# Moving sums of squares, a weight's low part and residual steps between engines ahead of a gate projection, in a two-block fp32 kernel

### What is the reference?

```python
def hybrid_layer(x, p_i, ...):
    ...
    mix = jnp.concatenate([y_ssd, y_sc], axis=-1) @ w_out      # the mixer: 2048 -> 1024
    x = x + rmsnorm(mix, norm_post)                            # sum of squares over features, residual
    gate = jax.nn.sigmoid(x @ w_ple_gate)                      # the gate projection: 1024 -> 1024
    return x + gate * (p_i @ w_ple_proj)
```

### What was edited?

It does four things. (1) The additions of the squares 9, 10 and 11 go from POOL to DVE; squares 0 and 8, which ACT wrote straight into `acc_a`, now go through the square buffer, and DVE copies them. (2) The low part of the gate's weight slot 1 goes from POOL to DVE. (3) The order is changed on three engines: DVE does residuals 3 to 7 before the block sums of C12, ACT writes the gate weight's high parts behind residual 7 and the squares 12 and 13, and POOL makes the low part of slot 0 behind the low parts 3 to 7 of x. (4) PE makes the sums and spreads at earlier steps: in the mixer after k = 4 and 2 in place of 5 and 4, in the gate after n = 5 and 11 in place of 9 and 14.

```diff
@@ POOL
         first_low(2)
-        square_added(9)
-        square_added(10)
         o_rest(27)
-        square_added(11)
+        for k in range(3, KT):
+            first_low(k)
         pool.wait_ge(o_prod, O_PROD + 25)
         rest(0, S_GATE + 1)
-        pool.wait_ge(o_prod, O_PROD + 27)
-        rest(1, S_GATE + 2)
-        for k in range(3, KT):
-            first_low(k)
@@ ACT
         def square_of(name, q):
             n = {"C11": 0, "C22": 8, "C12": 12}[name] + q
             act.wait_ge(o_add, O_ADD + {"C11": 0, "C22": 4, "C12": 8}[name] + q + 1)
-            if n % KT == 0:
-                act.wait_ge(o_prod, O_PROD + 14)
-                if n:
-                    act.wait_ge(o_acc, O_ACC + n)
-                A(acc_a[:, cols(n // KT)], o_block(name, q), ACT.Square).then_inc(o_acc, 1)
-            else:
-                if n >= 2:
-                    act.wait_ge(o_acc, O_ACC + n - 1)
-                A(o_square(n), o_block(name, q), ACT.Square).then_inc(o_sq, 1)
+            if n >= 2:
+                act.wait_ge(o_acc, O_ACC + n - 1)
+            A(o_square(n), o_block(name, q), ACT.Square).then_inc(o_sq, 1)
...
+        o_high(24)
+        o_high(25)
+        residual_high(0)
+        residual_high(1)
+        o_high(26)
+        residual_high(2)
+        o_high(27)
+        square_of("C22", 0)
+        square_of("C22", 1)
+        residual_high(3)
+        residual_high(4)
+        square_of("C22", 2)
+        residual_high(5)
+        residual_high(6)
+        square_of("C22", 3)
+        residual_high(7)
+        square_of("C12", 0)
+        square_of("C12", 1)
+        act.wait_ge(w_loaded[0], 16 * (S_GATE // 2 + 1))
+        act.wait_ge(o_prod, O_PROD + 25)
+        act.wait_ge(w_hi_done, S_GATE)
+        A(w_hi[:, 0, :], w_raw[:, 0, :], ACT.Copy).then_inc(w_hi_done, 1)
...
-        o_high(24)
-        square_of("C22", 0)
-        o_high(25)
-        residual_high(0)
-        residual_high(1)
-        o_high(26)
-        square_of("C22", 1)
-        square_of("C22", 2)
-        residual_high(2)
-        o_high(27)
-        square_of("C22", 3)
-        square_of("C12", 0)
-        act.wait_ge(w_loaded[0], 16 * (S_GATE // 2 + 1))
-        act.wait_ge(o_prod, O_PROD + 25)
-        act.wait_ge(w_hi_done, S_GATE)
-        A(w_hi[:, 0, :], w_raw[:, 0, :], ACT.Copy).then_inc(w_hi_done, 1)
-        residual_high(3)
-        square_of("C12", 1)
         weight_high(S_GATE)
-        residual_high(4)
         square_of("C12", 2)
-        residual_high(5)
         square_of("C12", 3)
-        residual_high(6)
-        residual_high(7)
@@ DVE
         def square_sum(n):
             c = cols(n // KT)
-            dve.wait_ge(o_sq, O_SQ + n - n // KT)
-            dve.wait_ge(o_acc, O_ACC + n)
-            TT(out=acc_a[:, c], in0=acc_a[:, c], in1=o_square(n), op=ALU.add).then_inc(o_acc, 1)
+            dve.wait_ge(o_sq, O_SQ + n + 1)
+            if n % KT == 0:
+                dve.wait_ge(o_prod, O_PROD + 14)
+                nc.vector.tensor_copy(acc_a[:, c], o_square(n)).then_inc(o_acc, 1)
+            else:
+                dve.wait_ge(o_acc, O_ACC + n)
+                TT(out=acc_a[:, c], in0=acc_a[:, c], in1=o_square(n), op=ALU.add).then_inc(o_acc, 1)
...
-        for n in range(1, 4):
+        for n in range(4):
             square_sum(n)
...
+        def weight_low(S):
+
+            dve.wait_ge(w_hi_done, S + 2)
+            dve.wait_ge(w_split, S + 1)
+            TT(out=w_lo[:, 1, :], in0=w_raw[:, 1, :], in1=w_hi[:, 1, :].bitcast(f32), op=ALU.subtract).then_inc(w_split, 1)
...
         residual(1)
         weight_sum(26)
         block_sum("C22", 1)
+        residual(2)
+        weight_sum(27)
         block_sum("C22", 2)
-        residual(2)
         block_sum("C22", 3)
-        weight_sum(27)
+        square_sum(8)
+        square_sum(9)
+        residual(3)
+        residual(4)
+        square_sum(10)
+        residual(5)
+        residual(6)
+        square_sum(11)
+        residual(7)
         block_sum("C12", 0)
-        residual(3)
+        square_sum(12)
         block_sum("C12", 1)
-        residual(4)
-        square_sum(12)
         square_sum(13)
         block_sum("C12", 2)
-        residual(5)
+        weight_low(S_GATE)
         square_sum(14)
         block_sum("C12", 3)
-        residual(6)
         square_sum(15)
-        residual(7)
         half_scale(1, 5)
@@ PE
-        mixer_tile(21, between=lambda k: mixer_sums(0, (o_acc, O_ACC + KT)) if k == 5 else None)
-        mixer_tile(22, between=lambda k: mixer_spread(0) if k == 4 else None)
+        mixer_tile(21, between=lambda k: mixer_sums(0, (o_acc, O_ACC + KT)) if k == 4 else None)
+        mixer_tile(22, between=lambda k: mixer_spread(0) if k == 2 else None)
...
         def in_gate(n):
-            if n == 9:
+            if n == 5:
                 mixer_sums(1, (o_acc, O_ACC + 2 * KT))
-            if n == 14:
+            if n == 11:
                 mixer_spread(1)
```

More of the change, by code:

```diff
@@ L1072, in first_low @@
                                     op=ALU.subtract).then_inc(half_lo, 1)
[L1074 to L1078, removed]
         for g in range(4):
```

### What does the profiler show before the change?

The page is one execution under the profiler, slowest core; times in us unless marked ns, Lnnn a source line. Parts: engine busy times, 40 slices in busy tenths (PEclk is TensorE's granted clock), DMA queues, the critical chain, the costliest instruction groups (busy, mean ns, idle before and its releaser), DMA issues.

```text
span 2387.7 us, 33055 instructions
## 1 busy us (share of the span) xinstructions
PE 2301.6 (96%) x12210; PEld 1862.0 (78%) x12210; DVE 1676.0 (70%) x2174; ACT 934.1 (39%) x1465; POOL 1182.2 (50%) x699
## 2 busy tenths in 40 slices
PE   7999999999989999999999999999999999999996
PEld 5787777778867776778778778888777888788885
DVE  6657878876797748435776776556787666776788
ACT  4455464442343323463423323222363333334344
POOL 4355667663535735445233333344365455566664
PEclk9999999999999999999999999999999999999998
DMA  5323333337245352343122222221135444844221
GB/s 215 132 99 117 125 127 111 123 128 265 71 177 203 107 158 85 128 137 127 41 67 79 83 66 79 84 88 64 60 123 181 151 154 164 330 177 172 93 107 71
DMA packets 135853, 302.58 MB, mean 127 GB/s; under 512 B 14113, under 2 KB 49953, under 8 KB 131122
## 3 DMA queue, kind: packets, MB, share of 16 engines
q1 hardware_dynamic: 102432, 247.39, 29.7%
q10 hardware_dynamic: 33298, 53.56, 6.9%
HBM read 222.21 MB, written 78.72 MB: 126 GB/s over the span
## 4 chain that ended last, share of the span: by engine, by line
PE 45%; DVE 8%; issue 3%; DMA 2%; ACT 2%; POOL 1%; DVEq 0%; SPq 0%; ACTq 0%
PE pt L4181 15%; PE pt L3634 11%; PE wk L4181 6%; PE wk L4008 4%; PE pt L4008 3%; DMA eb<-o_d 1%; PE wk L4192 1%; PE wk L4093 1%; DVE darg L3169 1%; PE pt L3650 1%; DVE eb L3251 1%; PE wk L4127 1%; PE wk L4131 1%; PE wk L4126 1%; DMA xs0f<-fx_d 1%
## 5 line engine op out<-in xcount | busy, mean ns | idle before, releaser
L977 POOL TENSOR_TENSOR w_hi<-w_raw,ones 128x1024 fp32r<-128x1024 f32 x54 | 106.1, 1966 | 438.2 <-PE pt L3634 397.5
L981 POOL TENSOR_TENSOR w_lo<-w_raw,w_hi 128x1024 fp32r<-128x1024 f32 x65 | 176.3, 2714 | 73.3 <-ACT w_hi L1282 65.7
L1151 POOL TENSOR_TENSOR wr_l<-raw,wr_h 128x512 fp32r<-128x512 f32 x80 | 136.6, 1713 | 83.4 <-ACT wr_h L2095 83.4
L1024 POOL TENSOR_TENSOR xl<-sraw,xh 128x512 fp32r<-128x512 f32 x80 | 137.6, 1730 | 80.8 <-ACT xh L1352 80.8
L3634 PE MATMUL pt<-h,w_hi 128*128 128x512 f32 x512 | 168.1, 409 | 0.0
L3634 PE MATMUL pt<-l,w_hi 128*128 128x512 f32 x512 | 158.5, 391 | 0.0
L3634 PE MATMUL pt<-h,w_lo 128*128 128x512 f32 x512 | 158.3, 390 | 0.0
L1121 POOL TENSOR_TENSOR l<-kq,h 128x512 fp32r<-128x512 f32 x64 | 89.2, 1405 | 103.0 <-ACT h L1777 103.0
L1151 POOL TENSOR_TENSOR wr_l<-fraw,wr_h 128x512 fp32r<-128x512 f32 x60 | 80.2, 1339 | 91.4 <-ACT wr_h L2095 91.4
L3634 PEld LDWEIGHTS pt<-l,w_hi 128*128 128x128 f32 x512 | 96.1, 188 | 20.9
L3634 PEld LDWEIGHTS pt<-h,w_lo 128*128 128x128 f32 x512 | 96.1, 188 | 20.9
(11 more groups left out here) (777 smaller groups left out, 7018.3 us busy)
## 6 DMA issues: line engine op xcount, KB each, us to landing
w_raw<-ws_d SPq DMA_DIRECT2D x94, 512.0 KB, 3.5
fx_d<-stg SPq DMA_DIRECT2D x106, 256.0 KB, 2.8
sraw<-ws_d SPq DMA_DIRECT2D x32, 512.0 KB, 5.8
fraw<-ws_d SPq DMA_DIRECT2D x32, 512.0 KB, 5.0
raw<-ws_d SPq DMA_DIRECT2D x32, 512.0 KB, 9.0
kq<-ws_d SPq DMA_DIRECT2D x14, 1024.0 KB, 5.5
xs0f<-fx_d SPq DMA_DIRECT2D x10, 1024.0 KB, 4.8
xs1f<-fx_d SPq DMA_DIRECT2D x9, 1024.0 KB, 4.9
```

The costliest lines, as they stand in the source:

```text
L977: nc.gpsimd.tensor_tensor(out=w_hi[:, u, :], in0=w_raw[:, u, :], in1=zeros, op=ALU.add).then_inc(w_hi_done, 1)
L981: nc.gpsimd.tensor_tensor(out=w_lo[:, u, :], in0=w_raw[:, u, :], in1=w_hi[:, u, :].bitcast(f32), op=ALU.subtract).then_inc(w_split, 1)
L1024: nc.gpsimd.tensor_tensor(out=lo, in0=sc_factor(n, SC_ORDER[i]), in1=hi.bitcast(f32), op=ALU.subtract).then_inc(sw_lo, 1)
L1151: nc.gpsimd.tensor_tensor(out=low, in0=src, in1=high.bitcast(f32), op=ALU.subtract).then_inc(wl_done, 1)
```

### How fast was the old version?

| what | us |
|---|---|
| median of 3 runs | 2384.33 |
| lowest and highest | 2381.81, 2389.41 |
| the profiled execution, its own time | 2389.41 |
| its span in the profile | 2387.7 |
| PE busy | 2301.6 (96%) |
| DVE busy | 1676.0 (70%) |
| ACT busy | 934.1 (39%) |
| POOL busy | 1182.2 (50%) |

### What was expected?

PE was taken to bound the kernel. Earlier steps with operands ready would gain 2.2 us, but slot 0's late weight split idles PE 6 us and brings the spread 3.8 us later: 2388 us, range 2381 to 2393.

### Did it help?

Slower: a run takes 0.59% more time than it did.

| | before | after |
|---|---|---|
| median | 2384.18 us of 6 runs | 2398.42 us of 6 runs |
| lowest, highest | 2381.71, 2389.41 | 2390.99, 2403.67 |
| span in the profile | 2387.7 | 2397.4 |
| PE busy, POOL busy | 2301.6, 1182.2 | 2302.7, 1168.5 |

The changed kernel is slower: ratio 1.0059, 95% interval 1.0038 to 1.0081. PE does the same work, and it stands longer. That is 12.7 us, where the medians are 14.2 apart. Call this stretch the hand-over.

A forecast was written before the change was run, and what follows sets the result against it.

The forecast's parts named there:

- no change: The outcome of a kernel time within 0.3%, given a chance of 0.74, against 0.08 for faster and 0.18 for slower.
- the place and the chain: At the gate's start PE idles 6 us for slot 0's low part, whose high part follows residual 7 and squares 12, 13.
- when DVE gets to C12's second block sum: On DVE before the gate: block sums, square additions and residuals, 12.9 us, plus some 0.8 of waiting, end at 794.0.
- waiting for ACT's squares: On DVE, up to the block sum of C12's second tile: some 0.8 us of waiting for ACT's square.
- five squares: On DVE, up to the block sum of C12's second tile: five square additions taking 0.7 us in total.
- The last weight sum: On DVE: it ended at 781.5 before; with two block sums now behind it, about 780.3 was expected.
- its unfavourable case: DVE's steps stretch as its last weight sum did (2.19 us), adding some 4 us more, to 2393 us.
- the six gate steps ahead of the sums: On PE in the gate: a step is 0.68 us, and the sums come six steps after the late start, at 802.2.
- The end of slot 0's low part: ACT's square (0.6), the high part (1.05) and POOL's low part (2.41) end at about 798.1 us.
- the spread: On PE in the gate: it comes at 807.1 us, 3.8 us later than before, and what hangs on it moves along.
- a second chain: DVE has the last square at about 802.2 us, when PE comes to the gate's sums.

### Why was the prediction wrong: the mechanism was right, two of its terms were too small and the clock had none?

The prediction said 2388 us, with a range of 2381 to 2393 and 0.74 for no change; the kernel takes 2398.42 us, slower than before by a ratio of 1.0059 (1.0038 to 1.0081).

**The main cause.** The new order puts the block sums and squares of C12 behind residuals 3 to 7 on DVE. ACT makes the high part of the gate's weight slot 0 behind the second of these squares, POOL makes the low part from it, and PE can't start the gate without it: PE idled 12.90 us where it had run on. With this order alone, put into the kernel before, the stretch from the end of the mixer to the end of the gate's first pair of tiles grew by 9.1 us (29.1 to 38.2) and the kernel took 2394.88 us, ratio 1.0053 (1.0031 to 1.0075). With the old order put back into the changed kernel, and all else kept, the stretch fell from 41.8 to 33.4 us and the kernel took 2391.59 us. The rest, 4.3 us, stays with the work moved to DVE and the earlier steps together; the earlier steps alone added 0.7 us to the stretch. By the medians 8.5 us stay, with an interval of 4.5 to 13.3.

The order needs the moved work to cost this much. With the order alone PE waited 7.02 us at the gate's start, and with the whole change 12.90. The rows of DVE say where the other 5.9 us come from. Between the end of its last weight sum and the end of C12's second block sum DVE took 14.8 us with the order alone (781.05 to 795.82) and 20.3 with the whole change (781.10 to 801.43). The squares 8 to 11, which the change put on DVE in this span, took 5.61 us of passes and 2.95 of waits there; with the order alone DVE instead stood 2.99 us for POOL to add square 11. The difference is 5.6 us, and so is that of the two spans.

**Right: the place and the chain.** The prediction said that PE would idle 6 us at the gate's start for the low part of slot 0, whose high part ACT makes behind its square of C12's second tile. The trace shows that wait, with POOL's low part as its releaser, at twice the length.

**Wrong: when DVE gets to C12's second block sum.** The prediction put its end at 794.0 us; it came at 801.43, 7.4 us later. Two terms of the sum were too small. First, it counted 0.8 us of waiting for ACT's squares; DVE waited 0.51, 1.22, 1.22 and 0.70 us, 3.65 in all. The two waits of 1.22 come from ACT's own order: the squares 10 and 11 stand behind the high parts of residuals 4 and 6, so DVE ends a residual, ACT converts it, only then squares, and DVE stands for both. Second, it took 0.7 us for each of five squares; they took 2.21, 0.69, 1.37, 1.34 and 1.26 us, 6.87 for 3.5. All but the one of 0.69 us ran beside POOL. DVE's copy of square 8 began at 782.82, while POOL was in a pass from 782.34 to 784.75, and ended at 785.03; the same copy of square 0, undisturbed, took 0.42 us. The last weight sum also ended 0.8 us later than forecast (781.10 for 780.3). Above the forecast these are 2.85, 3.4 and 0.8 us, 7.05 of the 7.4.

The stretching was in the profile before: there two additions of squares took 3.59 us together (787.83 to 791.42), the first of them beside a pass of POOL from 787.67 to 790.08, and the last weight sum took 2.19 us. The prediction had kept it for its unfavourable case and priced that at 4 us.

**Wrong: the clock.** No term stood for PE's clock. In the wait the granted clock fell from 1.00 to 0.50, the 1.2 GHz level, and the six gate steps ahead of the sums took 5.77 us for the 4.1 forecast, 1.7 us more. The end of slot 0's low part, forecast for 798.1 us, came at 805.83 (7.7 us), and with the 1.7 the spread, forecast for 807.1, came at 816.68. The Trainium skill, page "TensorE: Matmul & The Clock Gate", section "What's actually happening", says that idling puts the array back to 1.2 GHz. The trace agrees for this wait of 12.90 us: the matmuls behind it began 0.43 us apart, against 0.23 us at the upper level.

**Wrong: nothing was set down ahead of the gate.** The prediction starts from the kernel before at the gate, and has no term for the mixer. There PE took 76.3 us for a part of the mixer that took 74.2, with a wait of 1.76 us for the first half's last square and one of 0.94 us for a block sum.

**Right, but worth more than it said: a second chain.** The prediction said that DVE would have the last square at about the time when PE comes to the sums. In the changed kernel it was in at 809.74 us, 1.9 us ahead of the sums, and cost nothing. But it ends a second chain of nearly the same length, which shows as soon as the first is shortened. With the split of the weight put back early in the changed kernel, the gate started at once, PE then stood 10.84 us in front of the sums for the last square, the stretch was 41.3 us for 41.8, and the kernel took 2397.88 us. DVE brings the last square 28.6 us behind the end of its last weight sum (781.10 to 809.74), against 15.7 before (781.51 to 797.19); 2.50 of the 28.6 are DVE's own wait for slot 0's low part, so the two chains are not wholly apart.

**Why taking work from POOL bought nothing.** POOL's busy time fell from 1182.2 to 1168.5 us, but before, PE did not wait at the gate's start at all, and both things that it came to need late, slot 0's low part and the last square, now hang on DVE, which took the work. The low part of slot 1 shows it alone: on POOL it ended at 793.69 us before, and with the old order but the work on DVE it ended at 796.44 and PE waited 2.01 us for it. The Trainium skill, page "SBUF — State Buffer", section "Who interferes with whom", says that a DVE instruction with two SBUF inputs and a GpSimd instruction that reads SBUF share a read port, and that the later one is blocked until the first has finished. The trace agrees: the additions of squares (both inputs in SBUF) took 2.47 us beside POOL with the old order put back and 2.70 us with the weight's split early, and the second step of a residual, which has an operand in PSUM, was not stretched: the sum that starts at 793.66, inside POOL's pass from 793.51 to 794.78, took 0.69 us. So an addition moved from POOL to DVE is not done in 0.69 us there when POOL is in a pass next to it.

**Open.** How the 3.6 us between the old order with all the moved work (4.3) and the early steps alone (0.7) divide among the squares, the low part of slot 1 and the clock wasn't tried. The 5.9 us of the wait that come only with the order and the rest of the change together are put down to the moved squares by DVE's rows; a kernel with the order and the moved squares, but PE's old steps, would show it and was not run. The medians differ by 14.2 us, and the stretch and the mixer ahead of it by 14.8 in the two traces; the interval of the ratio, some 5 us to either side, holds both.

### What carries over to other kernels?

When you reorder an engine that others wait on, list everything that hangs on each instruction you move back, on every engine, and carry each to the instruction of the bottleneck that waits for it; the largest wait may only uncover a second one right behind it, so that undoing one gives nothing back. Count a pass on DVE by what it took beside POOL in the trace, not by its shortest time, and look in the idle brackets for round trips between two engines that both work in order. A wait of the matmul engine can cost more than its length, since the matmuls behind it may run at the lower clock.

### What did the runs show of the hardware that was not expected?

PE's clock fell behind short waits too. With PE's early steps alone in the kernel before, PE waited 0.89 us in front of its sums (eight matmuls of one column) and ran at once at full clock; about 2 us later the granted clock fell, to 0.75 in the stretch from 796 to 798 us and 0.50 to 800, and the six steps from sums to spread took 6.75 us, where the changed kernel took 5.03 at full clock. In the kernel before, PE waited 2.97 us ahead of the second half of tokens and the clock stayed at 1.00. With the new order alone it waited the same 2.97 us at the same place, and the clock fell to 0.50 from 818 to 820 us. So the length of one wait did not tell whether the clock falls.
